# Two forgetting-attention heads written as two interleaved generator chains

### Which function is being tuned?

```python
def fox_core(q, k, v, Fq, Fk, qpos, kpos):
    s = jnp.einsum('bqhd,bkhd->bhqk', q, k).astype(jnp.float32) * ATTN_SCALE
    s = s + (jnp.swapaxes(Fq, 1, 2)[..., :, None] - jnp.swapaxes(Fk, 1, 2)[..., None, :])
    causal = kpos[None, :] <= qpos[:, None]
    s = jnp.where(causal, s, -jnp.inf)
    p = jax.nn.softmax(s, axis=-1)
    return jnp.einsum('bhqk,bkhd->bqhd', p.astype(v.dtype), v)
```

### Which lines change?

A new generator `fox_chain` computes one FoX head with four PSUM banks (two for scores, one for the output, one for the row sums) and one half, 512 columns, of each work buffer. It takes the 1024 query columns in two passes of at most 512: columns 512 to 1023 against 16 key blocks, then columns 0 to 511 against 8. `run_interleaved` advances the two heads of a group by turns, one `yield` at a time, so that the operations of the two heads alternate in every engine's stream. The mask runs on diagonal blocks alone. With the default settings the barrier ahead of the first stick-breaking group is no longer recorded, and one VectorE memset of `gfB` is added ahead of a load near the end.

```diff
+        def fox_chain(ci, hh, h):
+            sbk, ob, db = 4 * ci, 4 * ci + 2, 4 * ci + 3
+            wo_ = 512 * ci
...
+            for base, pmax in ((512, 7), (0, 3)):
+                for bk_ in (ob, db):
+                    p.op("pe", lambda e, bk_=bk_, base=base: e.matmul(out=banks[bk_][:, :], lhsT=zero_b,
+                                                                    rhs=QT[:, hh, base:base + 512], start=True, stop=False),
+                         reads=[R_QT[hh], R_cst], writes=[RB[bk_]])
+                its = [(pp, io) for pp in range(pmax + 1) for io in (False, True)]
...
+                qk(0)
+                yield
+                for it in range(nit):
...
+                    if it + 1 < nit:
+                        qk(it + 1)
...
+                    p.op("dve", lambda e, bk=bk, lo=lo, ns=ns, s0=s0, tmp=tmp: e.scalar_tensor_tensor(
...
+                        op0=ALU.mult, op1=ALU.add), reads=[RB[bk], R_F2], writes=[Rtmp])
+                    yield
+                    p.op("act", lambda e, lo=lo, kb=kb, tmp=tmp, PT=PT: e.activation(
+                        out=PT[:, lo:512], in_=tmp[:, lo:512], func=AF.Exp, bias=Fneg[:, kb, h:h + 1], scale=1.0),
+                        reads=[Rtmp, R_F2], writes=[RPT])
+                    if diag:
+                        mk = other_first(pp) if is_other else MLE_b
+                        p.op("pool", lambda e, lo=lo, mk=mk, PT=PT: e.tensor_tensor(
+                            out=PT[:, lo:lo + 128], in0=PT[:, lo:lo + 128], in1=mk, op=ALU.mult),
+                            reads=[RPT, R_cst], writes=[RPT])
+                    yield
+                    last = (it == nit - 1)
+                    p.op("pe", lambda e, lo=lo, kb=kb, last=last, PT=PT: e.matmul(
+                        out=banks[ob][:, lo:512], lhsT=Vg[:, kb, hh * 128:(hh + 1) * 128], rhs=PT[:, lo:512],
+                        start=False, stop=last), reads=[R_Vg, RPT], writes=[RB[ob]])
+                    p.op("pe", lambda e, lo=lo, last=last, PT=PT: e.matmul(
+                        out=banks[db][:, lo:512], lhsT=ones_b, rhs=PT[:, lo:512], start=False, stop=last),
+                        reads=[RPT, R_cst], writes=[RB[db]])
+                    yield
+                p.op("dve", lambda e: e.reciprocal(out=fin_, in_=banks[db][:, :]), reads=[RB[db]], writes=[Rc["wC"]])
+                p.op("dve", lambda e: e.tensor_tensor(out=fin_, in0=banks[ob][:, :], in1=fin_, op=ALU.mult),
+                     reads=[RB[ob], Rc["wC"]], writes=[Rc["wC"]])
+                p.op("pool", lambda e, base=base: e.tensor_tensor(out=mixT[:, h, base:base + 512], in0=fin_,
+                                                                  in1=GT[:, hh, base:base + 512], op=ALU.mult),
+                     reads=[Rc["wC"], R_GT[hh]], writes=[R_mix[h]])
+                yield
...
-                        for hh in range(2):
-                            fox_head(hh, h0 + hh)
+                        if "oldfox" in DBG:
+                            for hh in range(2):
+                                fox_head(hh, h0 + hh)
+                        else:
+                            run_interleaved([fox_chain(0, 0, h0), fox_chain(1, 1, h0 + 1)])
                     elif "oldsb" in DBG:
                         pass
-                    if m == 1 and h0 == 0 and "oldsb" not in DBG:
+                    if m == 1 and h0 == 0 and ("oldsb" in DBG) != ("oldfox" in DBG):
                         p.barrier(scratch)
...
+            p.op("dve", lambda e: e.memset(gfB, 0.0), reads=[R_s7[1]], writes=[R_s7[1]])
             p.dma("sp", gfB, final_g.partition_broadcast(128), reads=[R_s7[1]], writes=[R_s7[1]])
```

More of the change, by code:

```diff
@@ L895, in sb_chain, with W, geom, qk @@
                 yield
+        def fox_chain(ci, hh, h):
+            sbk, ob, db = 4 * ci, 4 * ci + 2, 4 * ci + 3
+            wo_ = 512 * ci
+            Rc = R_ch[ci]
+            def W(buf):
+                return buf[:, wo_:wo_ + 512]
+            tmps = (W(wA), W(wB))
+            Rtmps = (Rc["wA"], Rc["wB"])
+            PTs = (W(hA), W(hB))
+            RPTs = (Rc["hA"], Rc["hB"])
+            fin_ = W(wC)
+            for base, pmax in ((512, 7), (0, 3)):
[4 more added lines that the diff above has]
+                its = [(pp, io) for pp in range(pmax + 1) for io in (False, True)]
+                nit = len(its)
+                def geom(it, base=base, its=its):
+                    pp, is_other = its[it]
+                    kb = 8 + pp if is_other else pp
+                    lo = max(pp * 128, base) - base
+                    return pp, is_other, kb, lo, pp * 128 >= base
+                def qk(it, base=base, geom=geom):
+                    pp, is_other, kb, lo, diag = geom(it)
+                    bk = sbk + it % 2
+                    p.op("pe", lambda e, bk=bk, kb=kb, lo=lo, base=base: e.matmul(
+                        out=banks[bk][:, lo:512], lhsT=KT[:, hh, kb * 128:(kb + 1) * 128],
+                        rhs=QT[:, hh, base + lo:base + 512], start=True, stop=True),
+                        reads=[R_KT[hh], R_QT[hh]], writes=[RB[bk]])
+                qk(0)
+                yield
+                for it in range(nit):
+                    pp, is_other, kb, lo, diag = geom(it)
+                    bk = sbk + it % 2
+                    tmp, Rtmp, PT, RPT = tmps[it % 2], Rtmps[it % 2], PTs[it % 2], RPTs[it % 2]
+                    if it + 1 < nit:
+                        qk(it + 1)
+                    ns = (512 - lo) // 128
+                    s0 = (base + lo) // 128
+                    p.op("dve", lambda e, bk=bk, lo=lo, ns=ns, s0=s0, tmp=tmp: e.scalar_tensor_tensor(
+                        out=tmp[:, lo:512].rearrange("p (s t) -> p s t", s=ns),
+                        in0=banks[bk][:, lo:512].rearrange("p (s t) -> p s t", s=ns), scalar=SCALE,
+                        in1=PB[:, h, s0:s0 + ns].unsqueeze(2).to_broadcast([128, ns, 128]),
+                        op0=ALU.mult, op1=ALU.add), reads=[RB[bk], R_F2], writes=[Rtmp])
[24 more added lines that the diff above has]
+                yield
```

### Where does the old version spend its time?

How to read it: one execution, slowest core, us unless ns; L and a number is a source line. 1 busy time by engine, 2 the same in 40 slices (tenths; PEclk the granted TensorE clock), 3 DMA queues, 4 the chain that set the end, 5 groups by cost and what they waited for, 6 DMA issues and landing times.

```text
span 3919.7 us, 51706 instructions; the slowest of 8 cores (3893.3 to 3919.7 us)
## 1 busy us (share of the span) xinstructions
PE 2733.5 (70%) x18253; PEld 1584.1 (40%) x18253; DVE 1011.5 (26%) x1774; ACT 806.3 (21%) x1843; POOL 710.6 (18%) x1020
## 2 busy tenths in 40 slices
PE   2887787869559568577534427699848787783993
PEld 2654453626216125144123303388623333342662
DVE  4223333232341442533412203200121111110112
ACT  3121212120331422422412201045300000000003
POOL 1011111121421412321311210011112222220000
PEclk9998888989569568577556658899878898896996
DMA  6240312122103004010049682245323433436442
GB/s 182 44 61 15 52 34 34 34 33 45 22 1 57 10 2 65 1 22 13 1 68 166 112 130 106 89 55 66 49 47 44 61 48 44 59 49 148 65 52 102
DMA packets 250972, 224.20 MB, mean 57 GB/s; under 512 B 21664, under 2 KB 223392, under 8 KB 244000
## 3 DMA queue, kind: packets, MB, share of 16 engines
q0 software_dynamic: 215104, 142.66, 27.5%
q1 hardware_dynamic: 35616, 78.23, 6.0%
HBM read 326.76 MB, written 36.73 MB: 93 GB/s over the span
## 4 chain that ended last, share of the span: by engine, by line
PE 58%; DMA 10%; DVE 10%; ACT 9%; issue 7%; POOL 3%; DVEq 0%; another core or an unknown queue 0%; ACTq 0%; POOLq 0%; SPq 0%
PE bank L1395 12%; PE bank L1318 7%; PE bank L1463 6%; PE bank L579 6%; PE bank L604 6%; PE bank L628 6%; PE bank L1217 4%; PE bank L590 3%; DMA arena<-w_out 3%; DMA arena<-w_in 3%; DVE arena L868 2%; ACT arena L831 2%; DVE arena L865 2%; ACT arena L872 1%; DMA arena<-cfk 1%
## 5 line engine op out<-in xcount | busy, mean ns | idle before, releaser
L1395 PE MATMUL bank<-arena 128*128 128x512 bf16 (+1 forms) x3072 | 515.2, 330 | 129.4 <-DMA arena<-w_in 128.8
L108 POOL DMA_DIRECT2D arena<-w_in x324 | 243.1, 778 | 905.6 <-PE bank L590 323.9
L1395 PEld LDWEIGHTS bank<-arena 128*128 128x128 bf16 x3072 | 237.3, 100 | 405.9 <-issue 185.8
L1463 PE MATMUL bank<-arena 128*128 128x384 bf16 (+3 forms) x1728 | 253.4, 310 | 62.9 <-DMA arena<-w_out 62.9
L546 DVE CAST arena<-bank 128x256 bf16<-128x256 f32 (+3 forms) x264 | 128.2, 496 | 569.6 <-PE bank L604 308.3
L544 ACT ACTIVATE arena<-bank 128x256 f32<-128x256 f32 (+3 forms) x224 | 109.0, 494 | 792.1 <-PE bank L590 381.6
L1318 PE MATMUL bank<-arena 128*128 128x256 bf16 (+1 forms) x2304 | 256.9, 274 | 0.6 <-DVE arena L1305 0.6
L579 PE MATMUL bank<-arena 128*128 128x512 bf16 (+1 forms) x1280 | 243.5, 355 | 1.2 <-POOL arena L126 1.2
L604 PE MATMUL bank<-arena 128*128 128x256 bf16 (+1 forms) x2176 | 239.9, 273 | 0.0
L1318 PEld LDWEIGHTS bank<-arena 128*128 128x128 bf16 (+1 forms) x2304 | 226.6, 100 | 31.6 <-issue 7.8
L628 PE MATMUL bank<-arena 128*128 128x512 bf16 (+1 forms) x1536 | 237.3, 317 | 0.0
(11 more groups left out here) (195 smaller groups left out, 3266.3 us busy)
## 6 DMA issues: line engine op xcount, KB each, us to landing
arena<-w_in POOLq DMA_DIRECT2D x320, 256.0 KB, 7.2
arena<-xall SPq DMA_DIRECT2D x24, 1024.0 KB, 5.3
arena<-w_out POOLq DMA_DIRECT2D x20, 768.0 KB, 7.3
arena<-cfk POOLq DMA_DIRECT2D x8, 1024.0 KB, 27.9
arena<-cfv POOLq DMA_DIRECT2D x8, 1024.0 KB, 28.9
arena<-csk POOLq DMA_DIRECT2D x8, 1024.0 KB, 17.7
arena<-csv POOLq DMA_DIRECT2D x8, 1024.0 KB, 22.3
arena<-w_out POOLq DMA_DIRECT2D x8, 1024.0 KB, 51.3
```

Source lines behind the costliest of these rows:

```text
L108: return e.dma_start(out=out, in_=in_)
L1395: p.op("pe", lambda e, bk=bk, col=col, n=n, k=k, wc=wc, t0=t0, t1=t1, slab=slab: e.matmul(out=banks[bk][:, col:col + n], lhsT=slab[:, k, w ...
L1463: p.op("pe", lambda e, bk=bk, c=c, i=i, rows=rows, n=n, gv=gv, sl_=sl_: e.matmul(out=banks[bk][0:rows, 0:n], lhsT=gv[:, i * 128:i * 128 + ...
```

### What were the times without the change?

| | before |
|---|---|
| median time (2 runs, 4162.69 to 4192.18) | 4177.43 us |
| the profiled execution's own time | 3921.23 us |
| its span on the slowest core | 3919.7 us |
| spans of the cores | 3893.3 to 3919.7 us |
| granted TensorE clock, mean of each core | 0.809 to 0.813 |
| TensorE matmul busy | 2733.5 us (70%) |
| VectorE busy | 1011.5 us (26%) |
| ScalarE busy | 806.3 us (21%) |
| GpSimd busy | 710.6 us (18%) |

### What happened to the run time?

New time over old: 0.977, so faster.

The changed kernel takes 3836.45 us in the median of 11 runs (3828.1 to 4006.33). Ten runs of the kernel before now have a median of 4004.19 us (3921.14 to 4192.18). The ratio is 0.977, with a 95% interval of 0.9751 to 0.979.

The account below looks back on a forecast made before the run. One head's chain latency bounds each FoX stretch; a second head fills waits. Turns 45, change of pass 8 and start 2 make 55 us against 77; 88 us in all, plus barrier 4.2, less memset 1 or 2, give 4087 us (4000 to 4145).

Parts of the forecast that it names:

- the level that the gain was taken from: Whole kernel: the median of 4177.43 us before the change, from which the forecast of 4087 us was reached.
- The size of the gain: Four FoX stretches: 55 us each against 77, so 22 us a group and 88 us in all.
- The turn: FoX loop from scores to values, through TensorE's in-order stream: 1.9 us a turn, 24 turns, about 45 us.
- the floor that the prediction named: FoX group: with the work hardly changed, VectorE's 36 us a group is the least time.
- Reciprocals in the open: Change of pass: each head needs a 3.35 us reciprocal and a multiply on VectorE, about 8 us uncovered.
- The barrier: The removed barrier: TensorE had been idle for 4.2 us there.
- The main doubt, the clock: FoX stretches: clock falls from 0.74 to 0.77 to 0.55, stretch about 67 us, gain only 40 us, kernel 4137 us.
- The way to a slower kernel: FoX heads in lockstep at low clock: 4 us a turn, 105 us a group, kernel about 4290 us; slower: chance 0.04.
- the work as hardly changed: FoX groups: matmul columns, VectorE operations, masks and reciprocals stay the same in number; ScalarE gets 64 more, smaller exponentials.

### Why was the prediction right about the gain and wrong about the time?

The main cause is the alternation of two heads. It fills waits that one head can't fill, and the wait of TensorE for the mask and exponential of its own head falls from 31.7 to 11.3 us in a FoX stretch. The stretches fall from about 77 to 56 us, 83 us in all, of 85 us by which the profiled spans differ. Shown by taking it away: with the same new code but one head after the other, a stretch took 98 us and the kernel 4001 to 4004 us, about 80 us more than the kernel before beside it (3915 to 3924 us).

- **The step that failed: the level that the gain was taken from.** Some 90 us (88 in the stretches, 4 for the barrier, less 1 or 2 for the memset) were taken off the median of 4177.43 us, which gave 4087 us, with a range of 4000 to 4145. But the profiled execution, whose rows gave those 90 us, took 3921.23 us, and the gap of 256 us between the two went without a question. The two timed runs had both been some 6% longer than the 3921 to 3939 us of the same kernel's other executions; they lay within 30 us of each other, so their spread gave no sign of it, but the profiled time beside them did. The same 90 us taken off 3921 make 3831, and the kernel took 3828 to 3843 us.
- **The size of the gain: right.** 55 us a stretch was forecast, and 55.6 to 57.1 measured. Some 90 us were forecast in all, and the profiled spans differ by 85.0. The measured ratio is 0.977 (0.9751 to 0.979).
- **The turn: close, and for the reason given.** A turn takes one key block of each of the two heads; 1.9 us was the estimate for a turn of full width, 1.71 measured. The reason was that the loop from scores to values passes through TensorE's in-order stream. With the score matmuls issued ahead of the value matmuls the turn fell to 1.29 us, the stretch to 43 us and the kernel to 3778 to 3781 us. So the floor that the prediction named, VectorE's 36 us, was not what bounded the new stretch (VectorE is busy 32.8 of 56 us). The Trainium skill's "PSUM — Partial Sum Buffer" (Engine vs sequencer instructions) says that matmuls start and complete in program order; the trace agrees, with 0.50 us in which TensorE waits for an exponential while the scores of the next turn stand behind it. That the sum came out as well is in part luck: 1.9 us was put at all 24 turns, and the two passes with their start took 46.6 us (30.2 and 16.4), where 45 and 2 were forecast. The eight turns of the second pass, narrower and all with a mask, took 2.05 us each at a clock of 0.71, which made up for the faster ones.
- **Reciprocals in the open: right.** At the change of pass 8 us were forecast for two reciprocals and two multiplies; VectorE takes 8.1 us there (293.14 to 301.27) and TensorE waits 6.6. With the reciprocals at that place doubled, the wait became 13.6 us and the stretch 62 us.
- **The barrier: right.** 4.2 us was the forecast from its wait, and 3.6 us went; with the barrier alone put back the wait of 4.17 us returned, and the stretches that were looked at did not change.
- **The main doubt, the clock: it went the other way.** The fear was that FoX would fall to the 0.55 of the stick-breaking stretch, which is interleaved too. It rose from 0.74 to 0.77 up to 0.81 to 0.84. So the alternation, which the two have in common, didn't lower it here. In the first stretch the clock was 1.00 in the first pass, with TensorE busy for 21.7 of 30.2 us, and 0.53 in the 8.8 us of the reciprocals, with TensorE busy for 2.2. With one head after the other the clock of a stretch was 0.53 to 0.57, and with the scores ahead 0.88. Why the stick-breaking stretch stays at 0.55 to 0.58 was not tested. The busy share of a stretch alone doesn't tell its clock: TensorE was busy for half of it in the kernel before, at 0.74, and for about half with one head after the other, at 0.57.
- **The way to a slower kernel**, a lockstep in which each turn waits for the other head at 4 us a turn, didn't come: the two heads share every stream in turns, but two turns of full width together took 3.42 us.
- **Left out of the prediction: that the split costs.** The prediction took the work as hardly changed. With the split into two passes of 512 columns and no alternation the stretch was 98 us against 77, at a clock of 0.53 to 0.57. The gain of 21 us is the net of some 20 us lost and 42 us won.

### What carries over to other kernels?

When a chain of engines waits for itself, a second independent chain in the same streams can fill its waits. TensorE's waits by releaser, in the one stage, show before anything is built how much there is to fill: here 31.7 us a stretch, of which 20.4 went. What the second chain needs, here a split into smaller links, can cost something too, and belongs into the sum. After that, look at the order within TensorE's stream: whatever feeds the next turn belongs ahead of what waits for this one; here that was worth another 13 us a stretch. And compare the median time with the profiled execution's own time before taking a gain in microseconds off either: here the gain was right to within some 5 us and the level was off by 256.

### What did the runs show of the hardware?

TensorE's granted clock inside one FoX stretch after the change (windows of the first pass, the reciprocals, and the second pass; the columns are start:end, us, busy us of TensorE, of its weight loads, of VectorE, ScalarE and GpSimd, each with its instructions, then the clock, the DMA share and GB/s):

```profile
263.00:293.20 30.20, 21.68 (x99) 7.79 (x100) 17.47 (x33) 20.27 (x35) 9.65 (x20) 1.00 0.31 36
293.20:302.00 8.80, 2.16 (x7) 0.59 (x8) 8.54 (x5) 0.00 (x0) 1.65 (x2) 0.53 0.00 0
302.00:318.39 16.39, 12.51 (x50) 4.65 (x49) 6.81 (x16) 8.23 (x16) 7.35 (x17) 0.71 0.01 2
```

The first pass runs at the full 2.4 GHz although TensorE is busy in only 21.7 of its 30.2 us. While the two reciprocals hold VectorE and TensorE idles, the clock falls to 0.53, about the 1.2 GHz level, and the second pass gets 0.71 on average. So the reciprocals may cost more than their own wait; that is not shown, since no run was without them. The Trainium skill's "TensorE: Matmul & The Clock Gate" (Part 1: The HAM clock gate) says that the engine's clock falls to half after idling and returns after sustained work; the trace agrees, with 1.00, 0.53 and 0.71.

A reciprocal of 128x512 from PSUM takes 3.36 us, and the multiply of the same shape beside it 0.69. Exponentials of 512 columns, 0.72 us each when alone, follow each other at 0.65 us when nothing stops them.
